# Later gate-row loads, normalisations in pieces, and two accumulator banks in the long attention of one transformer layer on eight cores

## What was changed

- The gate rows are issued when w_u has landed, instead of when w_v has.
- In the long attention the sums alternate between banks 4 and 5 by head, and the side work takes banks 6 and 7 in turn. The short attentions keep bank 4, and 5 to 7.
- The normalisation of P1's input leaves the end of P0's projections on VectorE; it is woven into steps 1 and 2 of P0's attention, in two halves, and the front of P1 follows one step later.
- The copies of P1's latents out of PSUM pass from VectorE to ScalarE.
- In group O the norm of the latents and the rotation of the keys become two pieces of side work, and two squares and the rstd of O move one step later. Some entries of `WEAVE` move by a step.

```diff
-    WEAVE = {"S": ["k", "k", "m", "kx", "m", "xx", "xx", "xx", "kxx", "m", "xx", "xx", "mx", "x", "ms", "x", "xm", "xx", "xx", "km",
+    WEAVE = {"S": ["kk", "", "m", "kx", "m", "xx", "xx", "xx", "kxx", "m", "xx", "xx", "mx", "x", "xms", "x", "xm", "xx", "xx", "km",
                    "s", "m", "ky", "sy", "tym", "sy", "kym", "kym", "kyt", "fm", "fm", "ffm", "tff", "mff", "f", "fm", "f", "f", "f", ""],
-             "P0": ["oo", "offf", "offf", "tsffs", "sffs", "toff", "oo", "toof"],
+             "P0": ["oo", "oy", "oyff", "tsfffs", "sfffs", "tof", "ooff", "tooff"],
...
-                        at[key] = Q[5 + n % 3]
+                        at[key] = Q[6 + n % 2] if g == "S" else Q[5 + n % 3]
...
     def acc_bank(g, h):
-        return Q[4]
+        return Q[4 + h % 2] if g == "S" else Q[4]
...
         def copy_lat(g, tiles):
             for t in tiles:
                 b = bank_of("lat", g, t)
                 act.wait_ge(*b.full.at(("lat", g, t)))
-                act.activation(out=lat[:, t, :], in_=b.ap[:, 0:448], func=AF.Copy).then_inc(b.out_act.mark(("lat", g, t)))
+                if g == "P1" and t == 0:
+                    act.wait_ge(*lat_dve.at(("P0", "krb")))
+                    act.wait_ge(*nkr_out.at("P0"))
+                m = 448 if g == "S" else 416
+                act.activation(out=lat[:, t, 0:m], in_=b.ap[:, 0:m], func=AF.Copy).then_inc(b.out_act.mark(("lat", g, t)))
...
             for t in range(4):
+                if g == "P1":
+                    copy_lat(g, [t])
                 yield
...
-                if n < 2:
-                    square("O", 2 + n)
-                if n == 1:
+                if n in (1, 2):
+                    square("O", 1 + n)
+                if n == 2:
                     x_rstd("O")
...
+        def lat_norm_O():
+            dve.wait_ge(*stats_act.at((("lat", "O"), "rstd")))
+            dve.wait_ge(*lat_dve.at(("S", "krb")))
+            dve.tensor_tensor(out=ckvn_f[:, :, :], in0=lat_o[:, :, 0:128], in1=stat[:, 76:80].unsqueeze(2).to_broadcast([128, 4, 128]), op=ALU.mult).then_inc(lat_dve.mark(("O", "ckv")))
+            dve.wait_ge(*lat_dve.at(("O", "ckv")))
+            dve.tensor_tensor(out=ckvn[:, :, :], in0=ckvn_f[:, :, :], in1=gkv_bc[:, :].unsqueeze(1).to_broadcast([128, 4, 128]), op=ALU.mult).then_inc(lat_dve.mark(("O", "ckvn")))
+
+        def rope_O():
+            turn_keys(lat_o[:, :, 128:160], lat_o[:, :, 160:192], 640, "O")
+            add_keys(lat_o[:, :, 128:160], lat_o[:, :, 160:192], "O")
...
-            if g == "P0":
-                x_norm("P1", range(4))
...
-            lat_norm("O")
+            lat_norm_O()
+            yield
+            rope_O()
             yield
...
         def normalised(g):
-            for t in range(5):
-                yield
+            if g == "P0":
+                for t in range(5):
+                    yield
             x_norm(g, (0, 1))
             yield
             x_norm(g, (2, 3))
...
-        sp.wait_ge(*w_v_in.at("w"))
+        sp.wait_ge(*w_u_in.at("w"))
         gate_rows_dma(4)
         gate_rows_dma(5)
```

More of the change, by code:

```diff
@@ L396, in side_banks @@
         contents = {"S": {"m": [[("m", j, i)] for j in LAST_MODS for i in range(2)], "k": [[("K", "S", k)] for k in LATE_K], "f": f["P0"], "y": [[]] * 7,
-                          "x": [[]] + [[("h", "O", kc)] for kc in range(8)] + [[("lat", "O", t)] for t in range(4)] + [[], [], [("ckvT", "O")]] + [[(kind, "S", k)] for kind, k in OTHER]},
-                    "P0": {"o": o["S"], "f": f["P1"]},
+                          "x": [[]] + [[("h", "O", kc)] for kc in range(8)] + [[("lat", "O", t)] for t in range(4)] + [[], [], [], [("ckvT", "O")]] + [[(kind, "S", k)] for kind, k in OTHER]},
+                    "P0": {"o": o["S"], "f": f["P1"], "y": [[]] * 2},
                     "P1": {"o": o["P0"], "p": [[]] + [[("h2", 0, 2 * i), ("h2", 0, 2 * i + 1)] for i in range(4)]}}
@@ L693, in attention @@
             steps = steps_of(g)
-            parts = {"S": {"t": turns(g), "m": mods(), "k": late_keys(g), "s": sgu(g), "f": front("P0"), "x": other(), "y": normalised("P0")}, "P0": {"t": turns(g), "o": out_proj("S"), "s": sgu(g), "f": front("P1")},
+            parts = {"S": {"t": turns(g), "m": mods(), "k": late_keys(g), "s": sgu(g), "f": front("P0"), "x": other(), "y": normalised("P0")}, "P0": {"t": turns(g), "o": out_proj("S"), "s": sgu(g), "f": front("P1"), "y": normalised("P1")},
                      "P1": {"t": turns(g), "o": out_proj("P0"), "s": sgu(g), "p": prep_first()}}[g]
@@ L1016, in normalised @@
         def normalised(g):
-            for t in range(4):
-                square(g, t)
+            if g == "P0":
+                for t in range(4):
+                    square(g, t)
+                    yield
+                x_rstd(g)
                 yield
-            x_rstd(g)
-            yield
             yield
@@ L1307, in front_lat @@
                     dve.wait_ge(*lat_dve.at((full_before(g), "ms")))
-                if g == "S":
+                if g != "P0":
                     dve.wait_ge(*b.out_act.at(("lat", g, t)))
@@ L1321, in front_lat @@
                 dve.bn_stats(out=bnl[:, t, 1, :], in_=lat[:, t, 256:384]).then_inc(lat_dve.mark((g, t, "bn")))
-                if g == "S" and t:
+                if g != "P0" and t:
                     aggregate(t - 1)
@@ L1348, in lat_sums_O, with turn_keys, add_keys @@
             dve.tensor_tensor(out=stat[:, 72:76], in0=stat[:, 72:76], in1=agg_o[:, :, 1], op=ALU.add).then_inc(lat_dve.mark(("O", "ms")))
+        def turn_keys(kr, ks, k0, g):
+            cosk = CT[:, k0:k0 + 128].rearrange("p (t f) -> p t f", f=32)
+            sink = ST[:, k0:k0 + 128].rearrange("p (t f) -> p t f", f=32)
+            dve.tensor_tensor(out=kr, in0=kr, in1=cosk, op=ALU.mult)
+            dve.tensor_tensor(out=ks, in0=ks, in1=sink, op=ALU.mult).then_inc(lat_dve.mark((g, "turned")))
+        def add_keys(kr, ks, g):
+            dve.wait_ge(*lat_dve.at((g, "turned")))
+            dve.tensor_tensor(out=krb[:, :, 64:96], in0=kr, in1=ks, op=ALU.add).then_inc(lat_dve.mark((g, "krb")))
+        def lat_norm_O():
[7 more added lines that the diff above has]
+            add_keys(lat_o[:, :, 128:160], lat_o[:, :, 160:192], "O")
         def lat_norm(g):
@@ L1352, in lat_norm @@
             rstd = stat[:, 16:24].rearrange("p (t k) -> p t k", k=2)
-            lt, lo = (lat_o, 0) if g == "O" else (lat, 256)
-            rk = stat[:, 76:80].unsqueeze(2) if g == "O" else rstd[:, :, 1:2]
             if before(g):
@@ L1358, in lat_norm @@
                 dve.wait_ge(*nckv_out.at(before(g)))
-            dve.tensor_tensor(out=ckvn_f[:, :, :], in0=lt[:, :, lo:lo + 128], in1=rk.to_broadcast([128, 4, 128]), op=ALU.mult).then_inc(lat_dve.mark((g, "ckv")))
+            dve.tensor_tensor(out=ckvn_f[:, :, :], in0=lat[:, :, 256:384], in1=rstd[:, :, 1:2].to_broadcast([128, 4, 128]), op=ALU.mult).then_inc(lat_dve.mark((g, "ckv")))
             dve.wait_ge(*lat_dve.at((g, "ckv")))
@@ L1366, in lat_norm @@
                 dve.tensor_tensor(out=ckvn[:, :, :], in0=ckvn_f[:, :, :], in1=gk, op=ALU.mult).then_inc(lat_dve.mark((g, "ckvn")))
[L1367 to L1376, removed]
+                turn_keys(lat[:, :, 384:416], lat[:, :, 416:448], 512, g)
+                dve.tensor_tensor(out=cqn[:, :, :], in0=lat[:, :, 0:256], in1=rstd[:, :, 0:1].to_broadcast([128, 4, 256]), op=ALU.mult).then_inc(lat_dve.mark((g, "cqn")))
+                add_keys(lat[:, :, 384:416], lat[:, :, 416:448], g)
             else:
```

## The program it belongs to

```python
def _layer(x, mod, p, ctx_ckv=None, ctx_kr=None, rope=None):
    shift_a, scale_a, gate_a, shift_f, scale_f, gate_f = mod
    h = _rms(x, p['g_attn_pre']) * (1.0 + scale_a) + shift_a
    proj = h @ p['w_in']                     # cq 256 | ckv 128 | kr 32 | u 512 | v 512
    ...
    u, v = jax.nn.gelu(proj[..., i2:i3]), jax.nn.gelu(proj[..., i3:])
    q = (_rms(cq, p['g_q']) @ p['w_uq']).reshape(B, T, MLA_HEADS, QK_NOPE + QK_ROPE)
    ckv = _rms(ckv, p['g_kv'])
    ...
    attn = _attend(q, k, val)                # softmax attention, 8 heads
    sgu = _sgu(u, v, p['w_sgu'], p['b_sgu'], p['g_sgu'], p['beta_sgu'])
    mix = jnp.concatenate([attn, sgu], axis=-1) @ p['w_o']
    x = x + gate_a * _rms(mix, p['g_attn_post'])
    h = _rms(x, p['g_ffn_pre']) * (1.0 + scale_f) + shift_f
    f = jnp.square(jax.nn.relu(h @ p['w_ff1'])) @ p['w_ff2']
    x = x + gate_f * _rms(f, p['g_ffn_post'])
    return x, ckv, kr
```

## The kernel as it stood

| | us |
|---|---|
| median of 3 executions | 679.38 (678.9 to 680.79) |
| the profiled execution, its own time | 680.14 |
| span of its slowest core in the trace | 679.1 |
| spans of the eight cores | 673.5 to 679.1 |

### Profiler output for the unedited kernel

One profiled execution on the slowest core, in us unless ns is written; L12 is line 12 of the kernel. 1 busy time (PEld: TensorE's weight loads), 2 busy tenths in 40 slices (PEclk: granted clock), 3 DMA queues, 4 the chain that ended last, 5 costly groups with the idle time before them and its releaser, 6 DMA issues.

```text
span 679.1 us, 13057 instructions; the slowest of 8 cores (673.5 to 679.1 us)
## 1 busy us (share of the span) xinstructions
PE 576.5 (85%) x4265; PEld 356.2 (52%) x4265; DVE 324.9 (48%) x724; ACT 298.7 (44%) x636; POOL 39.3 (6%) x84
## 2 busy tenths in 40 slices
PE   0064778887988789877999999999999999999996
PEld 0042334434643444444566576666666667666762
DVE  4844485746478667663542153253234225325332
ACT  4123377458558545663343154234333315423231
POOL 7030001001010000101010000000000000000000
PEclk9997789898899999996999999999999999999999
DMA  7999977967491232639999510010001001001001
GB/s 182 163 163 141 190 137 128 198 111 130 144 213 33 52 74 83 128 60 152 164 167 173 92 63 1 1 62 3 1 1 64 1 1 64 1 1 55 10 1 63
DMA packets 15423, 58.85 MB, mean 87 GB/s; under 512 B 3212, under 2 KB 4992, under 8 KB 11392
## 3 DMA queue, kind: packets, MB, share of 16 engines
q0 software_dynamic: 9504, 48.32, 38.1%
q1 hardware_dynamic: 5856, 9.70, 5.3%
HBM read 86.80 MB, written 6.95 MB: 138 GB/s over the span
## 4 chain that ended last, share of the span: by engine, by line
PE 65%; DVE 10%; DMA 10%; issue 7%; ACT 6%; POOL 1%; DVEq 0%; ACTq 0%; POOLq 0%
PE ps L795 22%; PE ps L820 18%; DMA w_uqr_bf<-w_uqr 5%; DMA w<-w_ff 5%; PE ps L682 4%; PE ps L805 4%; PE ps L619 3%; PE ps L613 2%; PE ps L482 2%; PE ps L720 2%; PE ps L531 2%; PE ps L631 2%; PE ps L746 1%; DVE otmp L1548 1%; ACT junk L1045 1%
## 5 line engine op out<-in xcount | busy, mean ns | idle before, releaser
L795 PE MATMUL ps<-h2T,w 128*128 128x256 bf16 x1536 | 198.0, 275 | 3.9 <-DMA w<-w_ff 1.6
L795 PEld LDWEIGHTS ps<-h2T,w 128*128 128x128 bf16 x1536 | 150.2, 99 | 59.6 <-issue 6.4
L820 PE MATMUL ps<-w,hid 128*128 128x512 bf16 x640 | 160.2, 379 | 0.0
L1123 ACT ACTIVATE rl<-ps 128x256 f32<-128x256 f32 x192 | 73.4, 384 | 182.3 <-PE ps L795 178.7
L1631 DVE TENSOR_TENSOR hid<-rl 128x256 bf16<-128x256 f32 x160 | 67.0, 423 | 152.6 <-ACT rl L1123 147.4
L820 PEld LDWEIGHTS ps<-w,hid 128*128 128x128 bf16 x640 | 60.9, 98 | 46.9
L1096 ACT ACTIVATE PT<-ps 128x1024 bf16<-128x1024 f32 x56 | 57.2, 1023 | 26.7 <-PE ps L720 26.1
L682 PE MATMUL ps<-w_o_bf,catT 128*128 128x512 bf16 x192 | 46.6, 389 | 1.3 <-DVE otmp L1548 1.2
L805 PE MATMUL ps<-w,hidl 128*128 128x512 bf16 x128 | 32.0, 379 | 0.0
L472 PE MATMUL ps<-sT,wmA 128*128 128x2 bf16 x128 | 4.1, 165 | 31.7 <-DVE modB L1239 17.8
L1131 ACT ACTIVATE junk<-ps 128x512 bf16<-128x512 f32 x24 | 14.4, 601 | 37.3 <-PE ps L820 23.9
(11 more groups left out here) (267 smaller groups left out, 712.2 us busy)
## 6 DMA issues: line engine op xcount, KB each, us to landing
w<-w_ff POOLq DMA_DIRECT2D x16, 1024.0 KB, 17.9
wmB<-w_mod POOLq DMA_DIRECT2D x8, 1024.0 KB, 10.5
wmA<-w_mod POOLq DMA_DIRECT2D x4, 1024.0 KB, 21.8
xfP<-xp POOLq DMA_DIRECT2D x8, 512.0 KB, 11.1
xfS<-xs POOLq DMA_DIRECT2D x4, 512.0 KB, 8.7
xfO<-xs POOLq DMA_DIRECT2D x4, 512.0 KB, 46.0
w_o_bf<-w_o POOLq DMA_DIRECT2D x1, 2048.0 KB, 17.8
x<-xs POOLq DMA_DIRECT2D x4, 512.0 KB, 14.0
```

Source lines behind the costliest of these rows:

```text
L795: mm = pe.matmul(b.ap[:, 0:256], w1[fc // 4][:, kc, (fc % 4) * 128:(fc % 4 + 1) * 128], h2T[sg % 2][:, kc, :], start=kc == 0, stop=kc == 7)
L820: mm = pe.matmul(b.ap, hid[r][:, i * 128:(i + 1) * 128], w2[fc // 4][:, fc % 4, half * 512:(half + 1) * 512], start=fc == 0, stop=fc == 31)
L1123: act.activation(out=rl[fc % 2][:, :], in_=b.ap[:, 0:256], func=AF.Relu).then_inc(b.out_act.mark(("f1", sg, fc)))
```

## A guess before measuring

Before the long attention the kernel was taken to be bound by DMA. Gains of 3 + 2.4 + 1 = 6.4 us, of which 5.4 were kept, gave 674.0 us, range 668.5 to 679.5 us.

## On the chip

New time over old: 1.0106, so slower.

The changed kernel took 686.29 us (684.26 to 691.05, four executions) beside 679.71 us before: ratio 1.0106, interval 1.0071 to 1.014. It is slower, where faster was forecast, and lies above the range of 668.5 to 679.5 us. The profiled execution took 684.26 us, and the slowest of its cores spans 683.1 us. (Two of the four executions took 688.1 and 691.05 us, the longest with two cores at a granted clock of 0.91 over the whole span against 0.94 to 0.95 on the other six; the two shorter ones, 684.26 and 684.48 us, are still above all four of before, 678.9 to 680.79.)

The account below looks back on a forecast made before the run.

Parts of the forecast that it names:

- 3 us from earlier weights: Before the long attention: gate rows issued later leave their 26.2% DMA share to the weights, shortening TensorE's wait; about 3 us gained.
- 2.4 us from the long attention: Long attention: 5.4 us of waits for parked sums removed, less 3 us for fewer side banks; 2.4 us gained.
- 1 us from P0's attention: P0's attention: 1.41 us of normalisation go behind the first output products and transposes start later; about 1 us gained.
- two side banks instead of three cost 3 us: Long attention: a third side item, or the next step's first, waits for an eviction behind an exponential; 3 us lost.
- the moved normalisation gains 1 us: P0's attention: normalisation behind the first output products, with transposes later beside lighter work, is worth about 1 us.
- the gain would not come back: Stages after the front: the gates need their rows only well into the attention, so the 3 us gain stays.
- sums in two banks remove 5.4 us of waiting for parked sums: Long attention: value products wait 5.4 us for sums parked from bank 4; two banks remove nearly all of it.
- this way of failing: Long attention: with two side banks nearly each crowded step waits, 10 to 12 us, kernel about 682 us; slower given 0.14.
- lighter work beside the transposes: P0's attention: transposes that wait 3.9 us for VectorE start later, beside lighter work; part of the 1 us gain.
- The feed-forward part: Feed-forward: starts earlier by the sum of the gains, its weight loads being released by the same earlier steps.

## Looking back

### Why the prediction was wrong

The forecast was 674 us, as a sum of 3 us from earlier weights, 2.4 us from the long attention and 1 us from P0's attention, of which 5.4 us were kept. The kernel took 686.29 us, where it had taken 679.71. **The main cause: the side work of the long attention had two PSUM banks left instead of three, and P1's normalisation was woven between the output products on VectorE. With both put back the changed kernel took 670.05 us, with only the first put back 677.59, with only the second 676.27.** Both made TensorE wait at places where it had not waited, and most of the price was not the wait but the matmuls at a lower granted clock behind it. So two steps of the prediction failed: that two side banks instead of three cost 3 us (they cost 10.6), and that the moved normalisation gains 1 us (it cost 6.9). Both priced a wait by its own length and put the clock behind it at nothing. A third loss had no term at all: P1's later latents cost 3.4 us in P1's projections.

*The gate rows.* The step was right in kind and too small. It said that the gate rows take a quarter of the DMA engines' time while TensorE waits 9.6 us for w_uqr, so that loading them later is worth about 3 us. With this part alone the kernel before went from 679.9 to 672.73 us, a gain of 7.2 us; the long attention began 5.7 us earlier on the median core and 7.2 us earlier on the last one. The median core had w_uqr landed 24 us after its issue instead of 32, which is more than the share of 21 to 26% explains; the share counts engine time, but the weights' queue also moved faster, 0.98 MB in the 6.2 us up to the landing against 1.70 MB in 16.2 us before (one profiled core of each kernel). Why it gained that much was not separated. The Trainium skill, "DMA: Bandwidth & Descriptors", section "Queues, rings and completion order", says that an engine serves its queues in turn, packet by packet; the trace of the kernel before agrees so far that both queues made progress side by side (702 and 330 packets from 55.9 to 72.1 us). That the gain would not come back was right: every later stage kept its length.

*The banks.* The step said that sums in two banks remove 5.4 us of waiting for parked sums, and that two side banks instead of three take back 3 us. The first half holds in kind: those waits vanished, and with the two side banks kept, taking the alternation away lengthened the long attention from 98.1 to 101.2 us, so it is worth 3.1 us. The second half failed, by size and by mechanism. The third side bank alone is worth 10.6 us of this stage (90.6 us with it, 101.2 without, sums in one bank in both). In core 0, where the difference is 11.1 us, 2.7 us of it are idle time and 8.5 us longer matmuls: 792 matmuls were busy for 72.50 us at a mean granted clock of 0.92 with three side banks and 791 for 80.96 us at 0.83 with two. The prediction did name this way of failing, at 10 to 12 us, but as waits, and gave it a small chance.

*How the clock came in.* The granted clock has two levels in these rows: near 1.00 (2.4 GHz) and near 0.50 (1.2 GHz). In core 0 of the changed kernel it fell at 150 us, behind waits of 0.77 and 1.51 us in two successive steps, stayed at 0.50 for 24 us, in which TensorE was interrupted again by waits of 1.3, 0.9, 0.7, 0.6 and 0.4 us, and came back. With three side banks it fell in the same place, behind a wait of 1.83 us, but met only 0.7 and 0.2 us of waiting and was back after 10 us. Near the start of the stage it also fell in the changed kernel, in a wait of 1.72 us for the eviction of a key tile out of a side bank; with three side banks that wait and that fall are missing. In all, on the median core, the clock is low for 34.1 us of the long attention with two side banks, with the sums in turn or in one bank, and for 13.7 us with three. At half the clock 20.4 us more are at most 10.2 us of lost work (an estimate), which leaves room for the 8.5 us measured. A pair of score matmuls takes 0.59 us at the higher level and 1.04 us at the lower. The Trainium skill, "TensorE: Matmul & The Clock Gate", Part 1, says of this clock that "the default state is throttled, and activity releases the throttle"; the rows agree so far that the clock is at 0.50 and 0.52 in stretches behind waits and at 0.99 and 1.00 beside them, but they do not show which activity brings it back: one stretch of 15.1 us stayed at 0.50 with TensorE busy for 14.97 of them. That the waits cause the fall is read from their order in time and from the stages that got the clock back when the waits were taken away; a run that changes the clock alone was not made.

*P1's normalisation.* The step said that 1.41 us of it leave the chain of work that ended last, that it goes behind the first output products, and that this, with lighter work beside P1's transposes, is worth 1 us. It cost 6.9 us: with the normalisation alone put back, P0's attention took 38.7 us instead of 45.6. The place was misread. VectorE runs in order, and in the woven place each half of the normalisation stands behind VectorE's own work on the output products, which itself waits for ScalarE's squares; the last tile was written at 223.5 us, while TensorE had asked for it at 218.9. It stood still for 4.9 us, and worked for the next 15 us at a granted clock of 0.50. At the end of the projections the same work is done by 214 us, while TensorE has output products to do; it leaves a wait of 2.1 us there, and the stage keeps a mean clock of 0.96 instead of 0.81. Of the 6.4 us between the two in core 0, 1.6 are idle time and 4.8 longer matmuls.

*P1's later front.* The step expected lighter work beside the transposes, and so it was: without the woven normalisation, P0's attention fell from 43.2 to 38.7 us, and the 3.9 us in which the transposes waited behind the output products are gone from its waits. It overlooked the other end. The last latents of P1 moved from the sixth step to the eighth and last, and their statistics, norm and rounding take VectorE and ScalarE from 252.7 to 259.8 us, while TensorE has only two value projections to do before it needs them. It waits 4.2 us there, and P1's projections grew from 23.0 to 26.4 us, also with the normalisation put back. The two ends leave 4.5 - 3.4 = 1.1 us, close to the 1 us of the step, but by two larger terms that it did not see; that is luck. Whether the later steps or the copies of the latents on ScalarE did it, no run separates.

*The feed-forward part.* It keeps its length whatever happens in front of it (362.5 to 363.1 us in all eight kernels), as the prediction had it.

*What the sum missed besides.* The new order of the side work in the long attention, with the norm and the rotation of the other half in two pieces, is a gain of 4.1 us (94.7 to 90.6 us with the old banks; the gate rows alone left the stage at 94.4). Which of the two brings it was not separated. The gains of the change together carry it below the forecast of 674 us, to the 670.05 us measured without the two losses; most of that is the gate rows, with 672.73 us alone.

### What to carry to other kernels

Before a PSUM bank is taken from rotating side work to relieve an accumulator, count in the densest steps how many items claim a bank before the first of them is evicted: 5.4 us of visible waits, worth 3.1 us of the stage, were bought here with 10.6 us. Work is woven well only if it is ready when its reader asks: follow the in-order engine through all that stands ahead of it, at the first and at the last item. And price a new wait of TensorE by the stretch behind it, at the clock it will have there, not by the wait.

### What the runs showed of the hardware that was not expected

A stage can lose time with no more idle time: in core 0 the long attention idled 17.9 us with three side banks and with two, and took 90.4 and 99.0 us. One standstill of 4.9 us was followed by 15.1 us at a granted clock of 0.50, though TensorE was busy for 14.97 of them. In the long attention of core 0 a low stretch of 24 us followed waits of at most 1.51 us (the stretch at that place lasts 17 or 27 us on the other cores); that the waits caused it is read from the order in time.
